# FFN sub-layers of a two-stream trunk: five x-only steps in place of seven, with the context tiles' norm, turn and modulation placed earlier

## The chip, the core and the metric

The kernel runs on one core of a Trainium2 chip. The metric is the device time of one execution in microseconds (us); the median of three runs of the kernel before is 2439.71 us. A difference of about 0.2% (4.9 us) is what such a measurement can tell from no change.

TensorE (PE in the rows, PEld for its weight loads) multiplies, VectorE (DVE) and ScalarE (ACT) do the element-wise work, GpSimd (POOL) computes reciprocal roots of variances, and SyncE (SP) issues most transfers. Each engine executes its own instructions in the order in which they are written and waits on semaphores.

## What is computed

Two layers, each an FFN, a token mixer and a second FFN, on 256 latent tokens `x` and 256 context tokens `ctx` that share every weight. The last FFN works on `x` alone. The part that the change touches is

```
def modulate(x, shift, scale):
    return layer_norm(x) * (1.0 + scale) + shift

def swiglu(h, w1, w3, w2):
    return (jax.nn.silu(h @ w1) * (h @ w3)) @ w2

def ffn_sublayer(s, mods, w1, w3, w2, lw, lb):
    shift, scale, gate = mods
    h = modulate(s, shift, scale)
    return layer_norm(DEEPNORM_ALPHA * s + 0.5 * gate * swiglu(h, w1, w3, w2), lw, lb)
```

with D_MODEL = 1024 and D_FF = 2816. It is called as `x = ffn_sublayer(x, ...)` and `ctx = ffn_sublayer(ctx, ...)` with the same weights.

## The kernel before

Six sub-layers are numbered i = 0 to 5: FFN, mixer, FFN, FFN, mixer, FFN. The text calls i = 0, 2 and 3 the first, second and third FFN; i = 5, the last, has `x` alone and isn't touched. The tokens are four tiles of 128: tiles 0 and 1 are `x`, tiles 2 and 3 are `ctx`.

**Units and steps.** Weights arrive in units of 128 x 1024 numbers (512 KB) through a ring of four buffers. For each unit ScalarE makes a rounded copy `wh` (line 568) and VectorE the remainder `wl` (line 955). TensorE then forms a product in three parts (lines 1537 to 1539), 8 slices of the inner dimension, so 24 matmuls for one unit. An FFN's first half takes one step for each of the 22 column blocks p of w1 and w3: unit u+2q is the block of w1 and unit u+2q+1 that of w3 in step q. The matmul's moving side is the modulated input `hh`, `hl`: 256 columns when a step takes one stream, 512 when it takes both.

**Which steps take what** (`ffn_steps`). The first HEAD = 7 blocks are formed for `x` alone, the next 15 for both streams, and last the 7 blocks that `ctx` lacks are loaded again and formed for `ctx` alone: 29 steps. In this way TensorE can begin an FFN before the context tiles are ready.

**The context tiles** are prepared in the `x`-only steps, one chain for each tile t = 2, 3:

- VectorE: `residual(i, 3)` at step 0 (second and third FFN only); `front(i, t)` applies the last sub-layer's norm (lines 1095, 1100) and takes the statistics of the new norm (1023, 1029), at the start of steps 1 and 3. In the first FFN there is nothing to finish, and the statistics alone are taken at steps 1 and 2.
- GpSimd: `rstd` makes scale and bias of the norm from the statistics (lines 886 to 893).
- ScalarE: `normalise(i, t)` writes `tB` (line 575) at the start of steps 3 and 5.
- TensorE: `turn(i, t)` transposes `tB` in 8 instructions (line 1614), between the two units of steps 3 and 5. It waits for `pre_norm`, the normalised tile.
- ScalarE: after the sigmoid of that step (line 676) `modulate(i, t)` and `high` (8 instructions of line 588, one of line 598) make `hh`.
- VectorE: `rest(i, t)` makes `hl` (line 1109), tile 2 at the start of step 4, tile 3 in step 6 between the two products of the gate (lines 1248 and 1254).

TensorE waits for `h_lo` of both context tiles ahead of the first step with both streams, step 7. ScalarE copies unit v+4 when unit v is done, so the weights run two steps ahead.

**The rest of an FFN** (`ada`, `take_gates`, `turned_mods` and their counterparts on TensorE) makes the next sub-layer's modulation from the 15 two-stream steps on, at step numbers given by `FFN_ADA`, by `gate_step` (12) and by 17 and 22. The second half (`down`) multiplies by w2, 22 units for each stream.

Of the kernel before, what the change touches and what calls it, by code (L numbers as in the profile page):

```python
# [33 lines left out]
NT = TOK // P  # L34
# [3 lines left out]
KF = FF // P  # L38
# [18 lines left out]

AR = 2

HEAD = 7  # L60
FFN_ADA = (0,) * HEAD + (2, 2, 2, 2, 0) * 3 + (0,) * HEAD
LAST_ADA = (1,) * KD + (0,) * (KF - KD)
N_FIRST = KD

# [53 lines left out]
def trunk(nc, io, out):  # L118
# [3 lines left out]
    with ctx:  # L122
# [134 lines left out]
        def htiles(i):  # L257

            return NT if i < SUBS - 1 else LT
# [298 lines left out]
        def _(act):  # L558
# [11 lines left out]
            def normalise(i, t):  # L570

                act.wait_ge(pre_rstd, pre0(i) + t + 1)
                if t >= LT:
                    act.wait_ge(h_lo, pre0(i) + t - LT + 1)
                A.activation(tB[:, t % 2], x[:, t], ACT.Identity, scale=mv[:, 1, t, 2:3],
                             bias=mv[:, 1, t, 3:4]).then_inc(pre_norm, 1)

            def modulate(i, t):

                act.wait_ge(mods_ready, 2 * (i + 1))  # L580
                if i == 0 and t == LT:
                    act.wait_ge(shift_ctx, 1)
                act.wait_ge(h_turned, pre0(i) + t + 1)
                b = h_bank(i, t)
                y = ps[:, b:b + 2].rearrange("p a n -> p (a n)").rearrange("p (k n) -> p k n", k=KD)
                s = t // LT
                for k in range(KD):
                    ins = A.activation(tB[:, t % 2, k * P:(k + 1) * P], y[:, k], ACT.Identity, scale=modT[:, i % 2, 1, k, s:s + 1],  # L588
                                       bias=modT[:, i % 2, 0, k, s:s + 1])
                ins.then_inc(h_mod, 1)  # L590
                act.wait_ge(h_mod, act_modulated(i, t))
                high(i, t)
# [71 lines left out]
            def ffn(i):  # L664
                u, m = AT["w13", i], ff0(i)
                B, steps = in_banks(i), ffn_steps(i)
                for q, (p, lo, hi) in enumerate(steps):
                    v, j = u + 2 * q, q % 2
                    if htiles(i) == NT and q in (3, 5):
                        normalise(i, 2 + q // 4)  # L670
                    if q >= len(steps) - TAIL:
                        stage(i, AT["w2", i], g, KF, q - (len(steps) - TAIL))
                    rounded(v + 4)
                    act.wait_ge(unit_done, v + 1)
                    act.wait_ge(ff_mul, m + q + 1)
                    A.activation(sgf[:, j, lo:hi], ps[:, B[2 * j], lo:hi], ACT.Sigmoid).then_inc(ff_sig, 1)  # L676
                    if htiles(i) == NT and q in (3, 5):
                        modulate(i, 2 + q // 4)
                    if i == 0:
                        tables(q)  # L680
                    rounded(v + 5)
                down(i, AT["w2", i], g, KF)
# [252 lines left out]
        def _(dve):  # L935
# [155 lines left out]
            def front(i, t):  # L1091

                a = tA[:, t % 2]
                dve.wait_ge(post_stat, post0(i - 1) + t + 1)
                link(V.scalar_tensor_tensor(out=a, in0=a, scalar=mv[:, 0, t, 0:1], in1=lnw[:], op0=ALU.subtract, op1=ALU.mult))
                dve.wait_ge(post_rstd, post0(i - 1) + t + 1)
                n = 2 if i == SUBS and t == 1 else 1
                for h in range(n):
                    w = slice(h * D // n, (h + 1) * D // n)
                    V.scalar_tensor_tensor(out=x[:, t, w], in0=a[:, w], scalar=mv[:, 0, t, 2:3], in1=lnb[:, w], op0=ALU.mult,  # L1100
                                           op1=ALU.add).then_inc(x_ready, 1)
                if i < SUBS and t < htiles(i):
                    dve.wait_ge(x_ready, post0(i - 1) + t + 1)
                    stats(x[:, t], 1, i, t, pre_stat)
# [119 lines left out]
            def ffn(i):  # L1224
                u, m = AT["w13", i], ff0(i)
                B, steps = in_banks(i), ffn_steps(i)
                n_ada, n = KD * len(chunks(i)), 0
                pace, gate_step = (FFN_ADA, 12) if i + 1 < SUBS else (LAST_ADA, 9)
                for q, (p, lo, hi) in enumerate(steps):
                    v, j = u + 2 * q, q % 2  # L1230
                    sgb = sgf[:, j, lo:hi]
                    if i == 0 and q == HEAD + 8 + DEPTH:
                        decay_logs()
                    if htiles(i) == NT:
                        if i == 0 and q in (1, 2):
                            dve.wait_ge(ctx_in, 16 * LT)
                            stats(x[:, 1 + q], 1, 0, 1 + q, pre_stat)
                        if i and q == 0:
                            residual(i, 3)
                        if i and q in (1, 3):  # L1240
                            front(i, 2 + q // 2)
                        if q == 4:
                            rest(i, 2)
                    if q >= len(steps) - TAIL:
                        stage(i, g, KF, q - (len(steps) - TAIL))
                    split(v + 4)
                    dve.wait_ge(ff_sig, m + q + 1)
                    V.tensor_tensor(sgb, sgb, ps[:, B[2 * j], lo:hi], ALU.mult).then_inc(ff_gate, 1)  # L1248
                    if htiles(i) == NT and q == 6:
                        rest(i, 3)  # L1250
                    split(v + 5)
                    dve.wait_ge(ff_gate, m + q + 1)
                    dve.wait_ge(unit_done, v + 2)
                    V.tensor_tensor(g[:, p, lo:hi], sgb, ps[:, B[2 * j + 1], lo:hi], ALU.mult).then_inc(ff_mul, 1)
                    if q == gate_step:
                        for st in range(streams(i)):
                            b0 = free_bank(i, st)
                            take_gates(i, st, (b0, b0 + 1))
                    if i + 1 < SUBS and q in (17, 22):
                        turned_mods(i, (q - 17) // 5)  # L1260
                    for _ in range(pace[q]):
                        ada(i, n)
                        n += 1
                assert n == n_ada
                down(i, AT["w2", i], g, KF)
# [266 lines left out]
        def _(pe):  # L1532
# [76 lines left out]
            def turn(i, t):  # L1609

                b = h_bank(i, t)
                pe.wait_ge(pre_norm, pre0(i) + t + 1)
                for k in range(KD):
                    ins = T.transpose(ps[:, b + k // 4, (k % 4) * P:(k % 4 + 1) * P], tB[:, t % 2, k * P:(k + 1) * P], ident[:])  # L1614
                ins.then_inc(h_turned, 1)
# [88 lines left out]
            def ffn(i):  # L1704
                u, m = AT["w13", i], ff0(i)
                B, src = in_banks(i), (hh, hl)
                gate_step = 12 if i + 1 < SUBS else 9
                if i % 3 == 2 and not both(i - 1):
                    turn(i, 0)
                    turn(i, 1)  # L1710
                pe.wait_ge(h_lo, pre0(i) + LT)
                for q, (p, lo, hi) in enumerate(ffn_steps(i)):
                    v, j = u + 2 * q, q % 2
                    if hi == TOK and lo == 0:
                        pe.wait_ge(h_lo, pre0(i + 1))
                    pe.wait_ge(ff_mul, m + q + 1)
                    form_a(v, B[2 * j], src, hi, n0=lo)
                    if htiles(i) == NT and q in (3, 5):
                        turn(i, 2 + q // 4)
                    if q == gate_step:  # L1720
                        for st in range(streams(i)):
                            b0 = free_bank(i, st)
                            ada_gates(i, st, (b0, b0 + 1))
                    if i + 1 < SUBS and q == 17:
                        pe.wait_ge(gate_ready, gate_halves(i + 1))
                        ada_turns(i, 0)
                    if i + 1 < SUBS and q == 22:
                        pe.wait_ge(mods_ready, 2 * i + 3)
                        ada_turns(i, 1)
                    form_a(v + 1, B[2 * j + 1], src, hi, n0=lo)  # L1730
                pe.wait_ge(gate_ready, gate_halves(i + 1))
                if i + 1 < SUBS:
                    pe.wait_ge(mods_ready, 2 * (i + 2))
                down(i, AT["w2", i], KF)
# [354 lines left out]
```

## Time and profile before

| | us |
|---|---|
| median of three runs (2438.8 to 2440.68) | 2439.71 |
| the profiled execution, its own time | 2442.21 |
| its span in the profile | 2440.4 |
| PE busy in the span | 2361.8 |
| DVE busy in the span | 1606.0 |
| ACT busy in the span | 930.2 |
| mean granted clock of TensorE | 0.988 of 2.4 GHz |

The span is what the trace covers; 1.8 us of the execution lie outside it. A busy share says how much of the span an engine had work in flight; matmuls overlap their successors, so the duration of one is longer than the distance to the next, and distances between starts tell how fast TensorE goes. Positions below are in us from the start of the span: the first FFN's first half begins at 42.57, the second's at 1056.45, and the third's lies at about 1434.

### The profile page before, as it was taken

The numbers are of one execution on the slowest core, as the hardware profiler recorded it, in microseconds if no ns is written. First come the engines' busy times: TensorE is split into PE (matmuls) and PEld (weight loads), VectorE is DVE, ScalarE is ACT, GpSimd is POOL, SyncE is SP. The second block draws the span as 40 slices with busy tenths as digits, with TensorE's granted clock in tenths as the row PEclk, the third lists the DMA queues.
The fourth block names the chain that finished last, engine by engine and source line by source line (L and its number), as shares of the span: only waits on it lengthen the run. The fifth ranks groups of instructions, "written<-read, shape, count | busy, mean of one in ns | idle before, by whom it ended". The sixth has DMA issues, their size and how long they took to land.

```text
span 2440.4 us, 33007 instructions
## 1 busy us (share of the span) xinstructions
PE 2361.8 (97%) x13244; PEld 2044.6 (84%) x13244; DVE 1606.0 (66%) x2128; ACT 930.2 (38%) x1373; POOL 126.9 (5%) x158
## 2 busy tenths in 40 slices
PE   6999999999999999999999999999999999997998
PEld 4888988998877888798889898889889886996996
DVE  7567658856378545686675786675687555677656
ACT  3422355432136222252224463224455224443443
POOL 1000001101100000010000110000010010000000
PEclk9999999999999999999999999999999999998999
DMA  8555655651133435345546475446555253774763
GB/s 297 158 166 176 190 194 171 175 180 60 51 108 84 146 104 163 122 139 164 172 154 204 170 223 168 161 158 201 184 180 184 81 149 84 235 239 152 222 203 125
DMA packets 466443, 396.31 MB, mean 162 GB/s; under 512 B 34148, under 2 KB 418292, under 8 KB 466036
## 3 DMA queue, kind: packets, MB, share of 16 engines
q1 hardware_dynamic: 450704, 386.98, 50.0%
q10 hardware_dynamic: 15588, 7.23, 1.1%
q8 instruction: 105, 1.72, 0.3%
q14 instruction: 46, 0.38, 0.0%
HBM read 392.99 MB, written 1.17 MB: 162 GB/s over the span
## 4 chain that ended last, share of the span: by engine, by line
PE 86%; DVE 8%; ACT 2%; issue 2%; DMA 1%; ACTq 0%; POOL 0%; SPq 0%; DVEq 0%
PE ps L1537 26%; PE ps L1539 26%; PE ps L1538 26%; DVE wl L955 2%; PE ps L1794 1%; PE ps L1872 1%; PE ps L1851 1%; PE ps L1960 1%; DVE st L1023 1%; ACT wh L568 1%; DMA araw<-in_ada_w 1%; PE ps L1579 1%; ACT tB L588 1%; PE ps L1614 1%; DVE hl L1109 1%
## 5 line engine op out<-in xcount | busy, mean ns | idle before, releaser
L955 DVE TENSOR_TENSOR wl<-raw,wh 128x1024 fp32r<-128x1024 f32 x560 | 682.1, 1221 | 604.6 <-ACT wh L568 603.3
L568 ACT ACTIVATE wh<-raw 128x1024 fp32r<-128x1024 f32 x560 | 591.7, 1059 | 1218.3 <-PE ps L1539 1161.2
L1537 PE MATMUL ps<-hh,wh 128*128 128x256 f32 (+1 forms) x2736 | 895.0, 327 | 16.2 <-DVE hl L1109 14.7
L1538 PE MATMUL ps<-hl,wh 128*128 128x256 f32 (+1 forms) x2736 | 886.9, 324 | 0.0
L1539 PE MATMUL ps<-hh,wl 128*128 128x256 f32 (+1 forms) x2736 | 886.8, 324 | 0.0
L1537 PEld LDWEIGHTS ps<-hh,wh 128*128 128x128 f32 x2736 | 523.2, 191 | 61.9 <-DVE hl L1109 10.5
L1538 PEld LDWEIGHTS ps<-hl,wh 128*128 128x128 f32 x2736 | 523.2, 191 | 41.5 <-issue 1.0
L1539 PEld LDWEIGHTS ps<-hh,wl 128*128 128x128 f32 x2736 | 523.0, 191 | 40.9
L970 DVE SCALAR_TENSOR_TENSOR acc<-araw,c,acc 128x1024 f32<-128x1024 f32 x210 | 258.9, 1281 | 49.8 <-DMA araw<-in_ada_w 48.0
L1537 PE MATMUL ps<-wh,stage_h_f 128*128 128x512 f32 x616 | 240.8, 391 | 2.0 <-DVE stage_l_f L1187 2.0
L1538 PE MATMUL ps<-wl,stage_h_f 128*128 128x512 f32 x616 | 239.8, 389 | 0.0
L1539 PE MATMUL ps<-wh,stage_l_f 128*128 128x512 f32 x616 | 239.8, 389 | 0.0
L1537 PEld LDWEIGHTS ps<-wh,stage_h_f 128*128 128x128 f32 x616 | 115.6, 188 | 28.1 <-DVE wl L955 4.4
L1539 PEld LDWEIGHTS ps<-wh,stage_l_f 128*128 128x128 f32 x616 | 115.6, 188 | 24.1
L1538 PEld LDWEIGHTS ps<-wl,stage_h_f 128*128 128x128 f32 x616 | 115.7, 188 | 23.5
L886 POOL TENSOR_SCALAR mv<-mv 128x1 f32<-128x1 f32 x35 | 34.7, 992 | 1451.6 <-DVE mv L1029 1451.5
L1537 PE MATMUL ps<-wh,hh 128*128 128x512 f32 x192 | 77.7, 405 | 3.9 <-DVE wl L955 3.8
L1539 PE MATMUL ps<-wh,hl 128*128 128x512 f32 x192 | 75.8, 395 | 0.0
L1538 PE MATMUL ps<-wl,hh 128*128 128x512 f32 x192 | 75.8, 395 | 0.0
L1187 DVE TENSOR_TENSOR stage_l_f<-g,stage_h_f 128x256 fp32r<-128x256 f32 x154 | 64.5, 419 | 0.0
L613 ACT ACTIVATE stage_h_f<-g 128x256 fp32r<-128x256 f32 x154 | 61.6, 400 | 0.0
L1248 DVE TENSOR_TENSOR sgf<-sgf,ps 128x256 f32<-128x256 f32 (+1 forms) x109 | 57.3, 525 | 0.6 <-ACT sgf L676 0.6
(185 smaller groups left out, 2269.2 us busy)
## 6 DMA issues: line engine op xcount, KB each, us to landing
raw<-in_ffa_w SPq DMA_DIRECT2D x204, 512.0 KB, 4.2
raw<-in_ffb_w SPq DMA_DIRECT2D x168, 512.0 KB, 4.0
raw<-in_mix_w_in SPq DMA_DIRECT2D x148, 512.0 KB, 4.1
araw<-in_ada_w SPq DMA_DIRECT2D x136, 512.0 KB, 5.0
raw<-in_ret_w_out SPq DMA_DIRECT2D x16, 512.0 KB, 4.4
raw<-in_na_fou_w_out SPq DMA_DIRECT2D x16, 512.0 KB, 3.9
raw<-in_mix_w_o SPq DMA_DIRECT2D x16, 512.0 KB, 3.5
raw<-in_ada_w SPq DMA_DIRECT2D x8, 512.0 KB, 5.2
```

What stands on the lines that cost most here:

```text
L568: A.activation(w_home(u)[0], raw[:, s, :], ACT.Copy).then_inc(w_rounded, 1)
L588: ins = A.activation(tB[:, t % 2, k * P:(k + 1) * P], y[:, k], ACT.Identity, scale=modT[:, i % 2, 1, k, s:s + 1], bias=modT[:, i % 2, 0, k ...
L613: A.activation(sh_[:, q % slots(i)], src[:, k0, half * SEQ:(half + 1) * SEQ], ACT.Copy).then_inc(stage_hi, 1)
L886: link(G.tensor_scalar(m[:, 1:2], m[:, 1:2], EPS, None, ALU.add))
L955: V.tensor_tensor(low, raw[:, s, :], f(high), ALU.subtract).then_inc(w_split, 1)
L970: ins = V.scalar_tensor_tensor(out=acc[:, st], in0=araw[:, m % AR], scalar=c, in1=acc[:, st], op0=ALU.mult, op1=ALU.add)
L1023: ins = V.bn_stats(st[:, which, t % 2, 6 * k:6 * k + 6], src[:, k * 512:(k + 1) * 512])
L1187: V.tensor_tensor(sl_[:, q % slots(i)], src[:, k0, half * SEQ:(half + 1) * SEQ], f(sh_[:, q % slots(i)]), ALU.subtract).then_inc(stage_lo, 1)
L1248: V.tensor_tensor(sgb, sgb, ps[:, B[2 * j], lo:hi], ALU.mult).then_inc(ff_gate, 1)
L1537: T.matmul(out, a[0], b[0], start=start, stop=False)
L1538: T.matmul(out, a[0], b[1], start=False, stop=False)
L1539: return T.matmul(out, a[1], b[0], start=False, stop=stop)
```

## The change

HEAD becomes 5. The three FFNs then have 5 steps with `x` alone, 17 with both streams and 5 with `ctx` alone, 27 in all; the step numbers of the modulation work follow HEAD. The context tiles' chain is placed anew: `front(i, 3)` at step 2 in place of 3, `normalise`, `turn` and `modulate` at steps 2 and 3 in place of 3 and 5, `rest(i, 2)` at step 3 in place of 4 and `rest(i, 3)` at step 4 in place of 6. `residual(i, 3)` and `front(i, 2)` stay at steps 0 and 1. The diff, cut to its core (the numbers of the modulation work, which keep their distance to HEAD, are shown for VectorE only):

```diff
-HEAD = 7
-FFN_ADA = (0,) * HEAD + (2, 2, 2, 2, 0) * 3 + (0,) * HEAD
+HEAD = 5
+FFN_ADA = (0,) * HEAD + (2, 2, 2, 2, 0) * 3 + (0,) * (KF - 15)
...
-                    if htiles(i) == NT and q in (3, 5):
-                        normalise(i, 2 + q // 4)
+                    if htiles(i) == NT and q in (2, 3):
+                        normalise(i, q)
...
-                    if htiles(i) == NT and q in (3, 5):
-                        modulate(i, 2 + q // 4)
+                    if htiles(i) == NT and q in (2, 3):
+                        modulate(i, q)
...
-                pace, gate_step = (FFN_ADA, 12) if i + 1 < SUBS else (LAST_ADA, 9)
+                pace, gate_step = (FFN_ADA, HEAD + 5) if i + 1 < SUBS else (LAST_ADA, 9)
...
-                        if i and q in (1, 3):
-                            front(i, 2 + q // 2)
-                        if q == 4:
+                        if i and q in (1, 2):
+                            front(i, 1 + q)
+                        if q == 3:
                             rest(i, 2)
...
-                    if htiles(i) == NT and q == 6:
+                    if htiles(i) == NT and q == 4:
                         rest(i, 3)
...
-                    if htiles(i) == NT and q in (3, 5):
-                        turn(i, 2 + q // 4)
+                    if htiles(i) == NT and q in (2, 3):
+                        turn(i, q)
```

What stands in a row on ScalarE in the second FFN, from the copy of the eighth weight unit on, with the semaphores that each instruction waits for. Before:

```order
L568 ACTIVATE wh<-raw 128x1024 [waits unit_done,loaded1]
L568 ACTIVATE wh<-raw 128x1024 [waits unit_done,loaded2]
L676 ACTIVATE sgf<-ps 128x256 [waits ff_mul,unit_done]
L568 ACTIVATE wh<-raw 128x1024 [waits unit_done,loaded3]
L575 ACTIVATE tB<-x_res,mv 128x1024 [waits h_lo,pre_rstd]
L568 ACTIVATE wh<-raw 128x1024 [waits unit_done,loaded0]
L676 ACTIVATE sgf<-ps 128x256 [waits ff_mul,unit_done]
L588 ACTIVATE tB<-ps,modT 128x128 [waits h_turned,mods_ready]
```

And in the changed kernel:

```order
L568 ACTIVATE wh<-raw 128x1024 [waits unit_done,loaded1]
L575 ACTIVATE tB<-x_res,mv 128x1024 [waits h_lo,pre_rstd]
L568 ACTIVATE wh<-raw 128x1024 [waits unit_done,loaded2]
L676 ACTIVATE sgf<-ps 128x256 [waits ff_mul,unit_done]
L588 ACTIVATE tB<-ps,modT 128x128 [waits h_turned,mods_ready]
L588 ACTIVATE tB<-ps,modT 128x128 x7
L598 ACTIVATE hh<-tB 128x8x128 [waits h_mod]
L568 ACTIVATE wh<-raw 128x1024 [waits unit_done,loaded3]
L575 ACTIVATE tB<-x_res,mv 128x1024 [waits h_lo,pre_rstd]
```

The norm of tile 2 (line 575) moved ahead of one sigmoid and two weight copies, and the norm of tile 3 now follows the modulation of tile 2 after one weight copy.

On TensorE, in the changed kernel, step 2 of the second FFN: the end of the step's first unit, the turn, and the start of its second unit.

```order
L1538 MATMUL ps<-hl,wh 128x256
L1539 MATMUL ps<-hh,wl 128x256
L1614 MATMUL ps<-ident,tB 128x128 [waits pre_norm]
L1614 MATMUL ps<-ident,tB 128x128 x7
L1537 MATMUL ps<-hh,wh 128x256 [waits w_split]
```

The same rows stood one step later before; the turn of tile 3 moved by two steps and now comes two units after this one.

On VectorE, the same FFN in the changed kernel, from the end of step 0: `front` of tile 2 in step 1 and the start of `front` of tile 3.

```order
L1254 TENSOR_TENSOR g<-sgf,ps 128x256 [waits unit_done,ff_gate]
L1095 SCALAR_TENSOR_TENSOR tA<-tA,mv,lnw 128x1024 [waits post_stat]
L1100 SCALAR_TENSOR_TENSOR x_res<-tA,mv,lnb 128x1024 [waits post_rstd,dve_step]
L1023 BN_STATS st<-x_res 128x6 [waits x_ready]
L1023 BN_STATS st<-x_res 128x6
L1029 BN_AGGR mv<-st 128x2 [waits dve_step]
L955 TENSOR_TENSOR wl<-raw,wh 128x1024 [waits w_rounded]
L1248 TENSOR_TENSOR sgf<-sgf,ps 128x256 [waits ff_sig]
L955 TENSOR_TENSOR wl<-raw,wh 128x1024 [waits w_rounded]
L1254 TENSOR_TENSOR g<-sgf,ps 128x256 [waits unit_done,ff_gate]
L1095 SCALAR_TENSOR_TENSOR tA<-tA,mv,lnw 128x1024 [waits post_stat]
```

Before, the four instructions of step 2 (lines 955, 1248, 955 and 1254 again) stood between the last two of these rows.

## Rows read from the trace of the kernel before

**Rows 1.** Busy time by engine, and the chain that ended last.

```profile
PE 2361.8 (97%) x13244; PEld 2044.6 (84%) x13244; DVE 1606.0 (66%) x2128; ACT 930.2 (38%) x1373; POOL 126.9 (5%) x158
...
PE 86%; DVE 8%; ACT 2%; issue 2%; DMA 1%; ACTq 0%; POOL 0%; SPq 0%; DVEq 0%
```

**Rows 2.** Timeline, ScalarE, second FFN: start, duration, work [idle before, releaser].

```profile
1071.21 1.06 ACT L568 ACTIVATE wh<-raw 128x1024 fp32r<-128x1024 f32 x1 [1.82 <-PE ps L1539]
...
1074.09 1.06 ACT L568 ACTIVATE wh<-raw 128x1024 fp32r<-128x1024 f32 x1 [1.55 <-PE ps L1539]
1075.06 1.23 ACT L575 ACTIVATE tB<-x_res,mv 128x1024 f32<-128x1024 f32 x1
1076.97 1.06 ACT L568 ACTIVATE wh<-raw 128x1024 fp32r<-128x1024 f32 x1 [0.69 <-PE ps L1539]
...
1078.20 2.89 ACT L588 ACTIVATE tB<-ps,modT 128x128 f32<-128x128 f32 x8
...
1082.09 1.04 ACT L568 ACTIVATE wh<-raw 128x1024 fp32r<-128x1024 f32 x1
1083.60 1.06 ACT L568 ACTIVATE wh<-raw 128x1024 fp32r<-128x1024 f32 x1 [0.47 <-PE ps L1539]
```

**Rows 3.** Timeline, ScalarE, first FFN, a step with both streams.

```profile
105.01 1.06 ACT L568 ACTIVATE wh<-raw 128x1024 fp32r<-128x1024 f32 x1 [4.38 <-PE ps L1539]
...
110.45 1.06 ACT L568 ACTIVATE wh<-raw 128x1024 fp32r<-128x1024 f32 x1 [3.90 <-PE ps L1539]
```

**Rows 4.** Timeline, TensorE, second FFN: turn of tile 2, start of step 7.

```profile
1076.71 1.03 PE L1614 MATMUL ps<-ident,tB 128*128 128x128 f32 x8
...
1099.82 0.50 PE L1537 MATMUL ps<-hh,wh 128*128 128x512 f32 x1 [1.06 <-DVE hl L1109]
```

**Rows 5.** Timeline, VectorE, second FFN: `front` of tile 2, first and last instruction.

```profile
1066.56 1.28 DVE L1095 SCALAR_TENSOR_TENSOR tA<-tA,mv,lnw 128x1024 f32<-128x1024 f32 x1
...
1070.51 0.21 DVE L1029 BATCH_NORM_AGGREGATE mv<-st 128x2 f32<-128x12 f32 x1
```

**Rows 6.** Timeline, GpSimd: last instruction of tile 2's norm, first, second, third FFN.

```profile
57.33 0.24 POOL L893 TENSOR_SCALAR mv<-mv 128x1 f32<-128x1 f32 x1
...
1073.42 0.23 POOL L893 TENSOR_SCALAR mv<-mv 128x1 f32<-128x1 f32 x1
...
1450.29 0.23 POOL L893 TENSOR_SCALAR mv<-mv 128x1 f32<-128x1 f32 x1
```

**Rows 7.** Timeline, first FFN's turn of tile 2 on TensorE.

```profile
65.17 1.03 PE L1614 MATMUL ps<-ident,tB 128*128 128x128 f32 x8
```

**Rows 8.** Timeline, ScalarE, third FFN, copy released by step 2's first unit.

```profile
1448.12 1.06 ACT L568 ACTIVATE wh<-raw 128x1024 fp32r<-128x1024 f32 x1 [1.82 <-PE ps L1539]
```

**Rows 9.** Stretches: length; busy PE, PEld, DVE, ACT, POOL; TensorE clock; DMA share, GB/s.

```profile
567.20:569.20 2.00, 0.00 (x0) 0.00 (x0) 1.97 (x4) 0.00 (x0) 0.00 (x0) 1.00 0.00 0
570.40:573.40 3.00, 3.00 (x8) 2.34 (x8) 2.21 (x3) 1.85 (x3) 0.00 (x0) 0.50 0.03 11
1003.70:1006.50 2.80, 0.01 (x1) 0.00 (x0) 1.54 (x3) 2.69 (x7) 0.00 (x0) 1.00 0.03 10
1007.20:1010.20 3.00, 3.00 (x8) 2.30 (x7) 2.93 (x5) 3.00 (x6) 0.00 (x0) 0.50 0.54 184
1100.00:1103.00 3.00, 3.00 (x14) 2.43 (x15) 1.50 (x2) 0.00 (x0) 0.00 (x0) 1.00 0.72 212
```

**Rows 10.** Timeline, TensorE at half clock: last FFN's turns and first matmuls.

```profile
2230.55 3.68 PE L1614 MATMUL ps<-ident,tB 128*128 128x128 f32 x16 [11.51 <-ACT tB L575]
2239.38 0.58 PE L1537 MATMUL ps<-hh,wh 128*128 128x256 f32 x1 [5.16 <-DVE hl L1109]
...
2242.75 0.28 PE L1537 MATMUL ps<-hh,wh 128*128 128x256 f32 x1
```

**Rows 11.** Timeline, TensorE, first FFN: first matmul, first at full clock.

```profile
42.57 0.55 PE L1537 MATMUL ps<-hh,wh 128*128 128x256 f32 x1 [5.59 <-DVE hl L1109]
...
47.83 0.35 PE L1537 MATMUL ps<-hh,wh 128*128 128x256 f32 x1
```

More of the change, by code:

```diff
@@ L1258, in ffn @@
                             take_gates(i, st, (b0, b0 + 1))
-                    if i + 1 < SUBS and q in (17, 22):
-                        turned_mods(i, (q - 17) // 5)
+                    if i + 1 < SUBS and q in (HEAD + 10, HEAD + 15):
+                        turned_mods(i, (q - HEAD - 10) // 5)
                     for _ in range(pace[q]):
@@ L1706, in ffn @@
                 B, src = in_banks(i), (hh, hl)
-                gate_step = 12 if i + 1 < SUBS else 9
+                gate_step = HEAD + 5 if i + 1 < SUBS else 9
                 if i % 3 == 2 and not both(i - 1):
@@ L1723, in ffn @@
                             ada_gates(i, st, (b0, b0 + 1))
-                    if i + 1 < SUBS and q == 17:
+                    if i + 1 < SUBS and q == HEAD + 10:
                         pe.wait_ge(gate_ready, gate_halves(i + 1))
                         ada_turns(i, 0)
-                    if i + 1 < SUBS and q == 22:
+                    if i + 1 < SUBS and q == HEAD + 15:
                         pe.wait_ge(mods_ready, 2 * i + 3)
```

## The prediction, as it was put on record

> **What bounds the kernel now.** I read the page first, for the engine that sets the end: PE is busy for 97% of the span and makes up 86% of the chain that ended last [rows 1]. So time is won only where TensorE gets less to do or waits less, and anything that makes TensorE wait is paid in full. Then the timelines of the three FFNs' first steps, engine by engine, to see how the context tiles' chain lies beside TensorE's work; last the stretches in which TensorE had stood idle, for what its clock did.
>
> How fast TensorE goes: ScalarE copies a weight unit as soon as TensorE has finished the unit four before it, so the distance of two such copies is a unit's time. With `x` alone it is 1074.09 to 1076.97, 2.88 us for 24 matmuls or 120 ns each [rows 2]; with both streams 105.01 to 110.45, 5.44 us or 227 ns each [rows 3]. A turn of 8 transposes costs TensorE 1083.60 - 1076.97 - 2 x 2.88 = 0.87 us [rows 2]. Ahead of step 7 TensorE waits 1.06 us for the low part of tile 3 [rows 4].
>
> **The steps with both streams.** In each of three FFNs the change takes away 4 units with `x` alone and 4 with `ctx` alone, 8 x 2.88 = 23.04 us, and adds 4 units with both streams, 4 x 5.44 = 21.76 us. That is 1.28 us less for an FFN, 3.84 us in all, on the path. With them go four 512 KB loads, four copies and four remainders from each FFN; these lie beside TensorE's work (DVE 66%, ACT 38% busy [rows 1]) and are worth nothing. The numbers of the modulation work move with HEAD and keep their neighbours.
>
> The gain is what a matmul costs beside its columns: 2 x 120 - 227 = 13 ns for each merged pair, 96 pairs an FFN. The Trainium skill ("TensorE: Matmul & The Clock Gate", Back-to-back issue gap) gives the distance of isolated matmuls as columns over 2.4 plus 2.5 ns. By that a merged pair saves 2.5 ns, and the three FFNs 0.7 us instead of 3.84, which would put my sum 3 us higher; the rows' distances differ from it (120 against 109, 227 against 216), and I go by the rows.
>
> **The turn of tile 2.** It now stands after the first unit of step 2, that is the fifth unit, two units earlier than before. The turn before started at 1076.71, behind the seventh unit [rows 4], so the fifth ended at 1076.71 - 2 x 2.88 = 1070.95. What must be ready is the normalised tile. Its chain doesn't move: VectorE's `front` of tile 2 runs from 1066.56 to 1070.72 [rows 5], straight behind step 0, and stays there; GpSimd ends tile 2's norm at 1073.65 [rows 6]; ScalarE needs 1.23 us for the norm [rows 2], so it ends at 1074.88. TensorE stands for 1074.88 - 1070.95 = 3.93 us. Behind the waiting turn all of TensorE's queue stands, the next unit first; nothing can hide it. Before, the norm ran from 1075.06 to 1076.29, behind a weight copy, and was over 0.4 us ahead of the turn.
>
> In the third FFN the fifth unit's end shows by the copy at 1448.12 [rows 8], 0.26 us behind it as in the second (1071.21 against 1070.95), so 1447.86; GpSimd ends at 1450.52 [rows 6], the norm at 1451.75: 3.89 us. In the first FFN nothing is left of an earlier sub-layer: the turn at 65.17 [rows 7] puts the fifth unit's end at 59.41, and GpSimd is done at 57.57 [rows 6], the norm by 59.1 even behind a weight copy. No wait there.
>
> **The turn of tile 3** comes two units behind the first. Counted from the start T of tile 2's turn, TensorE is there at T + 0.87 + 5.76 = T + 6.63. ScalarE must by then have done: copy and sigmoid (1.23 us, from 1076.97 to 1078.20), modulation and high part of tile 2 (3.89, 1078.20 to 1082.09), a weight copy (0.97, 1074.09 to 1075.06) and the norm (1.23) [rows 2]. In the first FFN the copy starts 0.26 behind T, and the norm ends at T + 7.58: TensorE waits 0.95 us. In the second and third it can start at T; the norm ends at T + 7.3 and the wait would be some 0.65 us, if TensorE goes at full clock. VectorE's `front` of tile 3, now straight behind step 1, takes 4.2 us and GpSimd 2.9 more [rows 5, 6], ready at about T + 5.7: not last.
>
> **The clock.** Where TensorE stood still for 2 us and 2.8 us (from 567.2 and from 1003.7) the clock was granted at 1.00 in the pause and at 0.50, 1.2 GHz of 2.4, soon after it had started again [rows 9]. After the wait of 1.06 us that ends at 1099.82 it reads 1.00 [rows 4, 9], so a wait of that size in the first FFN costs no more than itself. Pauses of 3.9 us are longer than both, so I take half clock after each. What it costs: TensorE's records at half clock are 16 transposes in 3.68 us, 1.84 for a turn in place of 0.87, and 16 matmuls in 3.37 us (2239.38 to 2242.75), 211 ns in place of 120 [rows 10]. Full clock came back 3.37 us after the restart there, and 5.26 us after it in the first FFN (42.57 to 47.83) [rows 11]. The turn loses 0.97; of the 1.53 to 3.42 us left the share 1 - 120/211 = 0.43 is lost, 0.66 to 1.47. So 1.6 to 2.4 us, 2.04 in the middle, between the two rows, as neither is nearer. It takes the place of the 0.65 us at tile 3's turn: modulation starts at T + 2.1 and the norm ends at T + 8.2, when TensorE gets there at T + 8.3 or later.
>
> **The wait ahead of the first step with both streams** stays as it is. It hangs on the last `x`-only step: when its first unit is done, ScalarE copies and takes the sigmoid, VectorE multiplies, then makes the low part. From a turn of tile 3 at T3, ScalarE is done with that tile and one copy at about T3 + 6.0 and is next asked at T3 + 0.87 + 5.76 + 0.26 = T3 + 6.9. It is in time by 0.9 us, so the 1.06 us come again.
>
> **The sum.** First FFN -1.28 + 0.95 = -0.33; second -1.28 + 3.93 + 2.04 = +4.69; third -1.28 + 3.89 + 2.04 = +4.65. Together +9.0 us, with the clock's ends +8.2 and +9.8. It is made against the profiled execution (span 2440.4, own time 2442.21), which would become about 2451.2. That execution is 2.5 us above the median of the runs; a difference carries over, so the median goes from 2439.7 to **2448.7 us**, slower by 0.37%.
>
> **Rivals.** (1) The wait is there, but the clock isn't lowered, since the two pauses seen stand in other work. Then the tile 3 waits count: -3.84 + 0.95 + 3.93 + 3.89 + 2 x 0.65 = +6.2, 2445.9. Against it speak both rows.
>
> (2) Not slower: TensorE finds tile 2 normalised. This is the place between the fifth and sixth units, and the point from which it decides is 1070.95, or 1447.86 in the third FFN. It needs the chain through VectorE, GpSimd and ScalarE 3.9 us sooner than the rows, by a `front` that starts sooner or by `x`-only units that start later against it. Then -3.84 + 0.95 = -2.9 us, 2436.8, within 0.2%. Speaking for it: in the first FFN just this is so. Against it: the order of VectorE up to `front` of tile 2 is unchanged, and the end of residual, front and statistics is fixed by work that the change doesn't touch. If the tile 3 wait were hidden too, it would be -3.84, 2435.9, still within 0.2%; only if the 1.06 us ahead of the first both-stream step went as well in all three FFNs would it be -7.0, 2432.7, and I see nothing that takes it away.
>
> (3) More than the sum: ScalarE falls behind by more than the 0.9 us that it has to spare before the last `x`-only step, as two modulations now come in a row, or the low clock lasts longer than the longest row. Each us beyond goes straight into the wait for the low part, in up to three FFNs: 1 to 1.3 us each makes +12 to +13, 2451.7 to 2452.7.
>
> **Chances.** A measurement of this kernel can tell about 0.2% (4.9 us) from no change. The forecast 0.64, with its own range 2447 to 2450.5 (the clock's ends and a microsecond of spread between runs); rival 1 0.10; rival 3 0.12; rival 2 0.12 within 0.2%, and 0.02 for the still faster end. So slower 0.86, same 0.12, faster 0.02. The range 2444.9 to 2452.5 reaches from rival 1 less a microsecond to most of rival 3 and leaves out rival 2.
>
> **What would show it.** In the changed kernel's timeline TensorE's turn (line 1614) in the second and third FFN should carry an idle of about 3.9 us released by ScalarE's line 575, and take 1.8 us rather than 1; the granted clock should read 0.50 for some 3 to 5 us around it. In the first FFN tile 3's turn should wait about 1 us, tile 2's not at all. In the table of waits, TensorE for line 575 should grow from 11.5 us in one wait to about 20 in four. The wait for line 1109 should stay near 1.06 in each of the three. The PE matmuls with 512 columns should keep 227 ns and be 96 more in each FFN. I am wrong if line 575 of tile 2 ends before TensorE's fifth unit does, if the clock stays at 1.00 after the pauses, or if another wait shows up in the steps with both streams.

## The result, and the profile after

| | before | after |
|---|---|---|
| median of 9 runs each, us | 2439.71 | 2446.95 |
| lowest and highest | 2436.89, 2442.45 | 2446.03, 2448.88 |
| span of the profiled execution | 2440.4 | 2444.5 |

The changed kernel is slower: ratio 1.0031, interval 1.0022 to 1.0040, 7.2 us by the medians. Timed a second time beside other runs of the kernel before, it gave 1.0037 (1.0023 to 1.0051), 8.05 us (below).

The page after: span; busy time by engine; the chain that ended last (both against [rows 1]).

```profile
span 2444.5 us, 32347 instructions
...
PE 2359.2 (97%) x12956; PEld 2032.4 (83%) x12956; DVE 1591.8 (65%) x2104; ACT 917.7 (38%) x1355; POOL 127.6 (5%) x158
...
PE 84%; DVE 10%; ACT 2%; issue 2%; DMA 1%; ACTq 0%; POOL 0%; SPq 0%; DVEq 0%
```

TensorE has 288 matmuls fewer, the 96 of each FFN that the merging saves, and is busy 2.6 us less; yet the span is longer. So it stands still more. The table of waits tells for whom. After:

```profile
PE ps L1614 <- ACT tB L575: 20.0, 4, 11.5
PE ps L1537 <- DVE hl L1109: 14.7, 6, 5.6
```

Before, the same two groups:

```profile
PE ps L1537 <- DVE hl L1109: 14.7, 6, 5.6
PE ps L1614 <- ACT tB L575: 11.5, 1, 11.5
```

(Us in total, times, longest.) The turns waited once, in the last FFN, and now wait four times, for 8.5 us more. The wait for `hl` is what it was. Where the three new ones stand, and the one ahead of the first both-stream step, shows in TensorE's timeline of the changed kernel:

```profile
67.36 1.09 PE L1614 MATMUL ps<-ident,tB 128*128 128x128 f32 x8 [0.83 <-ACT tB L575]
...
1072.92 1.97 PE L1614 MATMUL ps<-ident,tB 128*128 128x128 f32 x8 [3.89 <-ACT tB L575]
...
1081.11 1.09 PE L1614 MATMUL ps<-ident,tB 128*128 128x128 f32 x8
...
1091.90 0.50 PE L1537 MATMUL ps<-hh,wh 128*128 128x512 f32 x1 [1.06 <-DVE hl L1109]
...
1454.13 1.14 PE L1614 MATMUL ps<-ident,tB 128*128 128x128 f32 x8 [3.82 <-ACT tB L575]
...
1462.31 1.04 PE L1614 MATMUL ps<-ident,tB 128*128 128x128 f32 x8
```

In the first FFN tile 3's turn waits, in the second and third tile 2's. What releases it in the second FFN is this chain, GpSimd's last step of the norm and then ScalarE's:

```profile
1071.37 0.23 POOL L893 TENSOR_SCALAR mv<-mv 128x1 f32<-128x1 f32 x1
...
1071.63 1.24 ACT L575 ACTIVATE tB<-x_res,mv 128x1024 f32<-128x1024 f32 x1 [4.31 <-POOL mv L893]
```

VectorE's `front` of tile 2 lies ahead of it from 1064.51 to 1068.67, as long a way as in [rows 5, 6]. All of it stands 2.05 us earlier than before, and this execution entered the FFN 2.06 us earlier (1054.39 against 1056.45); within the FFN nothing of the chain has moved. Only TensorE comes to it two units sooner.

TensorE's clock in the changed kernel, in the columns of [rows 9]: the end of the second FFN's pause, the time behind it, and the return to full clock; then the same for the third FFN.

```profile
1070.00:1071.00 1.00, 0.00 (x0) 0.00 (x0) 1.00 (x2) 0.00 (x0) 0.92 (x2) 1.00 0.23 82
1072.90:1076.10 3.20, 3.18 (x15) 3.18 (x16) 3.13 (x5) 2.30 (x6) 0.38 (x1) 0.50 0.57 166
1077.00:1078.00 1.00, 1.00 (x11) 1.00 (x10) 0.06 (x1) 0.97 (x4) 0.83 (x3) 1.00 0.08 24
...
1453.00:1454.00 1.00, 0.00 (x0) 0.00 (x0) 0.96 (x2) 1.00 (x2) 0.00 (x0) 1.00 1.08 323
1454.10:1455.00 0.90, 0.87 (x9) 0.87 (x9) 0.90 (x1) 0.90 (x2) 0.00 (x0) 1.00 0.73 207
1455.10:1458.40 3.30, 3.30 (x18) 3.30 (x17) 3.10 (x6) 3.19 (x10) 1.39 (x2) 0.50 0.31 90
```

It reads 0.50 for 3.3 to 3.4 us after each pause, from the restart on in the second FFN and from 0.9 us behind it in the third; so the third FFN's turn took 1.14 us and not 1.8. At full clock tile 3's turn starts 6.63 us after tile 2's (0.87 for the turn, 2 x 2.88 for two units); here 1081.11 - 1072.92 = 8.19 and 1462.31 - 1454.13 = 8.18. So half clock costs 1.56 and 1.55 us.

**The balance.** I cut both executions at four events on TensorE. A is the stretch from the first FFN's first matmul to tile 2's turn in the first mixer, B from there to the second FFN's first matmul, C from there to tile 2's turn in the second mixer, and D from there to the last FFN's first matmul.

| stretch | holds | before | after | difference |
|---|---|---|---|---|
| A | first FFN | 402.35 | 402.50 | +0.15 |
| B | first mixer | 611.53 | 609.33 | -2.20 |
| C | second and third FFN | 776.97 | 785.56 | +8.59 |
| D | second mixer | 405.96 | 403.50 | -2.46 |

In C, merging gives -2 x 1.28. The copies of a both-stream step stand 5.44 us apart in the changed kernel too:

```profile
169.04 1.06 ACT L568 ACTIVATE wh<-raw 128x1024 fp32r<-128x1024 f32 x1 [3.90 <-PE ps L1539]
174.48 1.06 ACT L568 ACTIVATE wh<-raw 128x1024 fp32r<-128x1024 f32 x1 [4.38 <-PE ps L1539]
```

From the start of the last matmul before a wait to the start of the turn it is 4.16 and 4.09 us, where 0.12 is normal, so the pauses cost 4.04 and 3.97; the clock costs 1.56 and 1.55. That makes +8.56, measured +8.59. The change doesn't touch B and D. They differ with TensorE's clock in the mixers, to which I come back at the end; that is why the two spans differ by only 4.1 us.

A is +0.15 where -1.28 + 0.98 = -0.30 was due. It begins with the kernel's start at half clock, which differs from execution to execution: from the first matmul to tile 2's turn the change takes 17.19 us in this one and 16.04 in the other that was traced. From tile 2's turn on A takes 385.31 us in both; before, from the same place, 379.75 + 2 x 2.88 = 385.51. That is -0.20.

### The profile page after: what moved, and what is told of

Same layout as the page of the kernel before. It is cut to its first block, busy times and chain, and to the rows that moved or that the text cites. A ratio compares the mean times of both kernels' runs of the same rounds, so it can differ in the third digit from the quotient of the medians.

```text
span 2444.5 us, 32347 instructions
## 1 busy us (share of the span) xinstructions
PE 2359.2 (97%) x12956; PEld 2032.4 (83%) x12956; DVE 1591.8 (65%) x2104; ACT 917.7 (38%) x1355; POOL 127.6 (5%) x158
## 4 chain that ended last, share of the span: by engine, by line
PE 84%; DVE 10%; ACT 2%; issue 2%; DMA 1%; ACTq 0%; POOL 0%; SPq 0%; DVEq 0%
PE ps L1537 26%; PE ps L1539 25%; PE ps L1538 25%; DVE wl L955 2%; PE ps L1794 1%; DVE st L1023 1%; DMA araw<-in_ada_w 1%; PE ps L1872 1%; PE ps L1960 1%; ACT wh L568 1%; PE ps L1614 1%; PE ps L1851 1%; PE ps L1579 1%; ACT tB L588 1%; DVE tA L1095 1%
## 5 line engine op out<-in xcount | busy, mean ns | idle before, releaser
L955 DVE TENSOR_TENSOR wl<-raw,wh 128x1024 fp32r<-128x1024 f32 x548 | 667.5, 1222 | 622.9 <-ACT wh L568 621.8
L568 ACT ACTIVATE wh<-raw 128x1024 fp32r<-128x1024 f32 x548 | 579.1, 1059 | 1228.7 <-PE ps L1539 1200.9
L1537 PE MATMUL ps<-hh,wh 128*128 128x256 f32 (+1 forms) x2640 | 881.7, 334 | 16.2 <-DVE hl L1109 14.7
L1538 PE MATMUL ps<-hl,wh 128*128 128x256 f32 (+1 forms) x2640 | 873.1, 331 | 0.0
L1539 PE MATMUL ps<-hh,wl 128*128 128x256 f32 (+1 forms) x2640 | 873.1, 331 | 0.0
L1537 PEld LDWEIGHTS ps<-hh,wh 128*128 128x128 f32 x2640 | 507.0, 192 | 65.5 <-DVE hl L1109 10.5
L1538 PEld LDWEIGHTS ps<-hl,wh 128*128 128x128 f32 x2640 | 507.2, 192 | 45.0 <-issue 1.0
L1539 PEld LDWEIGHTS ps<-hh,wl 128*128 128x128 f32 x2640 | 506.4, 192 | 44.5
L588 ACT ACTIVATE tB<-ps,modT 128x128 f32<-128x128 f32 x152 | 54.9, 466 | 5.0 <-PE ps L1614 4.3
```

The lines of the kernel that those rows point to most:

```text
L568: A.activation(w_home(u)[0], raw[:, s, :], ACT.Copy).then_inc(w_rounded, 1)
L955: V.tensor_tensor(low, raw[:, s, :], f(high), ALU.subtract).then_inc(w_split, 1)
L1537: T.matmul(out, a[0], b[0], start=start, stop=False)
L1538: T.matmul(out, a[0], b[1], start=False, stop=False)
L1539: return T.matmul(out, a[1], b[0], start=False, stop=stop)
```

## Experiments

Every kernel stands beside its own runs of the kernel before: the chain alone and the two with borrowed numbers beside a median of 2442.92 (14 runs), the other four beside 2442.50 (19 runs). Ratios go by these. A ratio within 0.2% of 1 says little by itself, so the reading rests on the stretch C, of which each kernel has one trace (the change two). "C" is the stretch of the two FFNs defined above, in which the change itself takes 785.56.

**The change once more**, unaltered, for its spread.

> The changed kernel again, on the same chip as the others of this group, for their comparison and for the places that differ between executions. My theory: the stretch from the second FFN's first matmul to the second mixer's turn of tile 2 comes out at 785.6 us again, up to 0.9 us more where the clock falls earlier in a pause; the two mixers differ by 2 us either way from execution to execution, as their own pauses bring half clock in one and not in the other. A rival for the latter, that the change itself makes the mixers 2 us faster each, expects them as in the first trace: 609.3 and 403.5 us.

Measured: 2450.55 us (4 runs), ratio 1.0037 (1.0023 to 1.0051); C 785.62, 0.06 from the first time. The pauses are 3.87 and 3.82 us.

**The chain forward alone.** The context tiles' work stands where the change puts it, but seven blocks go through with `x` alone (against the changed kernel):

```
-HEAD = 5
+HEAD = 7
```

> The context tiles' chain placed as in the change, but HEAD left at 7. My theory: the loss comes from the chain's place alone. The turn of tile 2 waits 3.9 us and brings 1.6 us of half clock in the second and third FFN, tile 3's turn waits 1.0 us in the first, and the 1.06 us wait ahead of the first step with both streams goes in all three, as the low parts are now ready two steps early: +1.0 + 2 x 5.5 - 3.2 = +8.8 us, about 2448.5 us. The rival, that the steps with both streams cost the time (a slower pace or a new wait there), expects the same work as before less the 3.2 us: 2436.5 us.

Measured: 2450.45 us (4 runs), ratio 1.0039 (1.0024 to 1.0055); C 786.21. Moving the chain forward is by itself as slow as the whole change. Its TensorE timeline has the same pauses:

```profile
1075.14 1.44 PE L1614 MATMUL ps<-ident,tB 128*128 128x128 f32 x8 [3.88 <-ACT tB L575]
...
1456.23 1.97 PE L1614 MATMUL ps<-ident,tB 128*128 128x128 f32 x8 [3.82 <-ACT tB L575]
```

and its waits are

```profile
PE ps L1614 <- ACT tB L575: 20.0, 4, 11.5
PE ps L1537 <- DVE hl L1109: 11.5, 3, 5.6
```

Three of the six waits for `hl` are gone, the 1.06 us ahead of the first both-stream step: with two more `x`-only steps behind it, the chain is done in time. So moving the chain forward does gain something, 1.06 us of idle and some 0.3 around it in each FFN; but the change takes away the two steps that this needs, and has the 1.28 us of merging instead. The turns of the third FFN are 9.04 us apart here instead of 8.2: the clock was at 0.50 already in the last 1.6 us of the pause, and stayed there until 1461.4.

```profile
1453.60:1454.60 1.00, 0.00 (x0) 0.00 (x0) 1.00 (x2) 0.00 (x0) 0.90 (x2) 1.00 0.39 137
1454.60:1456.20 1.60, 0.00 (x0) 0.00 (x0) 1.56 (x3) 1.26 (x2) 0.23 (x1) 0.50 0.99 291
1456.20:1461.40 5.20, 5.17 (x24) 5.17 (x25) 4.09 (x6) 4.26 (x11) 2.07 (x4) 0.50 0.39 109
```

With 8.21 in the second FFN, C comes out as 4.04 + 3.97 + 1.58 + 2.41 - 2 x 1.36 = +9.3 against before; it is +9.24.

**Tile 2's norm with tile 0's numbers.** In the second and third FFN ScalarE's norm of tile 2 doesn't wait for GpSimd, only for the tile itself:

```
-                act.wait_ge(pre_rstd, pre0(i) + t + 1)
+                borrow = i in (2, 3) and t == 2
+                if borrow:
+                    act.wait_ge(x_ready, post0(i - 1) + t + 1)
+                else:
+                    act.wait_ge(pre_rstd, pre0(i) + t + 1)
...
+                w = 0 if borrow else t
```

The scale and bias of tile `w` are then read in place of tile `t`'s, so the values of `ctx` are wrong.

> The change, but in the second and third FFN the norm of tile 2 takes tile 0's scale and bias and waits for the finished x of tile 2 instead of GpSimd's results: GpSimd's part of the chain, 2.9 us, is out of it. The values of ctx are wrong for it. If tile 2's norm is all that stands in the way, this is the price of the two pauses: 2 x 5.5 us less than the change, near 2437. My theory reads the chain of tile 3 too: with no pause at tile 2's turn TensorE is at tile 3's turn 6.6 us later, near 1077.6 on the old clock, while tile 3's norm can't end before about 1081.3 (front behind step 1, GpSimd, ScalarE). So a wait of 3.7 us with half clock appears there in both FFNs in place of the one taken away, and the time stays within 1 us of the change's: 2447.

Measured: 2449.24 us (5 runs), ratio 1.0032 (1.0019 to 1.0045); C 786.30. Tile 2's wait is gone and nothing is gained. TensorE, second FFN:

```profile
1070.99 1.03 PE L1619 MATMUL ps<-ident,tB 128*128 128x128 f32 x8
...
1082.00 1.97 PE L1619 MATMUL ps<-ident,tB 128*128 128x128 f32 x8 [4.22 <-ACT tB L580]
```

The pause has moved to tile 3, 4.22 us here and 4.16 in the third FFN in place of 3.89 and 3.82, with half clock behind it; C is 0.7 us longer for it (786.30 against 785.56). Behind tile 2's chain stands that of tile 3, `front` behind `front` on VectorE, and without a pause ahead of it that is late in its turn.

**Both tiles' norms with borrowed numbers**, the same edit with `t >= 2`, tile 3 taking tile 1's numbers.

> As the last one, but tile 3 too takes another tile's scale and bias (tile 1's) in the second and third FFN and waits only for its finished x. The values of ctx are wrong for it. My theory: no pause is left but some 1 us at tile 3's turn in each of the three FFNs, where ScalarE's own work ends last, and the clock stays up; what is left is the price of the steps themselves: -3.84 + 3 x 1.0 = -0.9 us, 2438.8. The rival, that the steps with both streams cost time, expects it above 2441.

Measured: 2439.73 us (10 runs), ratio 0.9990 (0.9981 to 1.0000); C 776.42. Now the pauses and half clock are gone and the second FFN looks like the first:

```profile
1071.36 1.04 PE L1619 MATMUL ps<-ident,tB 128*128 128x128 f32 x8
...
1078.96 1.09 PE L1619 MATMUL ps<-ident,tB 128*128 128x128 f32 x8 [0.83 <-ACT tB L580]
```

With the order of the steps and all the merging of the change in place, this takes 9.1 us out of C. The loss lies in how late the two tiles' norms come, behind their statistics on VectorE and their scale and bias on GpSimd, and in nothing else that C shows. It measures the merging as well: C is 0.55 us below before, 0.28 an FFN, and -1.28 + 0.98 gives -0.30. The Trainium skill ("TensorE: Matmul & The Clock Gate", Back-to-back issue gap) has isolated matmuls at columns over 2.4 plus 2.5 ns apart; by that, as an estimate, C would be 2 x (-0.24 + 0.98) = 1.5 us above before. The trace doesn't agree, and the measurement decides.

**The pause filled.** The change, with 32 matmuls of 256 columns ahead of tile 2's turn in the second and third FFN, so that TensorE works while it waits:

```
+                    if htiles(i) == NT and q == 2 and i:
+                        pe.wait_ge(post_stat, post0(i - 1) + 3)
+                        for n in range(32):
+                            T.matmul(ps[:, h_bank(i, 2), 0:SEQ], hh[:, 0, 0:P],
+                                     hh[:, 0, 0:SEQ], start=True, stop=True)
```

> The change, with 32 matmuls of 256 columns (3.8 us at full clock) into the bank of tile 2's turn, ahead of that turn, in the second and third FFN; the turn overwrites what they leave. They take up the pause, so the wait isn't shorter, but TensorE works through it. My theory: the clock stays at 1.00, which gives back the 1.56 us that the trace of the change shows in each of the two, while tile 3's turn, which the slow stretch had covered, now waits 0.6 us: 2 x (1.56 - 0.6) = 1.9 us below the change, 2445. From the second FFN's first matmul to the turn of tile 2 in the second mixer (785.56 us in the change, 776.97 before) 783.7. The rival, that the slow turn is the price of the wait itself and not of the clock, expects no gain: 785.6.

A first form had these matmuls read `wh`, which ScalarE may overwrite meanwhile; there is no time of it.

Measured: 2447.28 us (7 runs), ratio 1.0023 (1.0013 to 1.0034); C 783.94, 1.6 less than in the change. TensorE, and the clock in a stretch behind the first turn:

```profile
1072.94 4.00 PE L1721 MATMUL ps<-hh 128*128 128x256 f32 x32
1076.97 1.09 PE L1614 MATMUL ps<-ident,tB 128*128 128x128 f32 x8
...
1084.29 1.09 PE L1614 MATMUL ps<-ident,tB 128*128 128x128 f32 x8 [0.48 <-ACT tB L575]
```

```profile
1077.00:1080.20 3.20, 3.20 (x28) 3.20 (x29) 3.13 (x5) 3.17 (x8) 0.43 (x1) 1.00 0.59 168
```

With work in the pause the clock stays at 1.00, and then TensorE stands 0.48 us for tile 3's norm (0.47 in the third FFN); the two turns are 7.32 and 7.31 us apart, 0.69 and 0.68 more than 6.63. This is the prediction's first rival made on purpose: the delay stays, half clock goes. Tile 2's turn stands 18.53 us behind the FFN's first matmul in both kernels, so what differs comes behind it. Half clock is a cost of its own, of 1.56 less the 0.69 that it hides: 2 x 0.87 = 1.7 us, measured 1.6. The ratios of this kernel and of the change overlap; what tells them apart is C.

**The remainder first.** The kernel before, with VectorE's `rest` of tile 3 at the start of step 6 and no longer between the gate's products:

```
                         if q == 4:
                             rest(i, 2)
+                        if q == 6:
+                            rest(i, 3)
...
-                    if htiles(i) == NT and q == 6:
-                        rest(i, 3)
```

> The kernel before, HEAD 7, with one thing moved: VectorE makes the low part of tile 3 at the start of step 6, before the weight remainder and the gate product of that step, not after them. The high part has been there for 2.5 us by then. My theory: the wait of 1.06 us ahead of the first step with both streams, which the change left as it was, hangs only on this place in VectorE's order, and goes in all three FFNs: 3 x 1.1 = 3.3 us less, 2436.4, and 776.97 - 2.2 = 774.8 us from the second FFN's first matmul to the second mixer's turn of tile 2. The rival, that the gate product of step 6, now 1.2 us later, becomes the bound, expects no gain.

Measured: 2437.08 us (11 runs), ratio 0.9981 (0.9972 to 0.9990); C 774.18 against 776.97. The first both-stream step starts without a wait:

```profile
1095.35 1.22 DVE L1109 TENSOR_TENSOR hl<-tB,hh 128x1024 fp32r<-128x1024 f32 x1
...
1096.92 0.40 PE L1537 MATMUL ps<-hh,wh 128*128 128x512 f32 x1
```

It saves 1.4 us in each of the two FFNs, where the idle in the trace was 1.06. So this wait costs TensorE some 0.3 us beyond the idle that is shown; at the turns it was 0.15.

**Six steps.** The kernel before with HEAD = 6: tile 2 is turned in step 3, that is behind the seventh unit as before, tile 3 one step later, its norm straight behind tile 2's modulation on ScalarE, and its `rest` in step 4; the modulation work's numbers follow HEAD. The core of it:

```
-HEAD = 7
+HEAD = 6
...
-                    if htiles(i) == NT and q in (3, 5):
-                        modulate(i, 2 + q // 4)
+                    if htiles(i) == NT and q in (3, 4):
+                        modulate(i, q - 1)
+                    if htiles(i) == NT and q == 3:
+                        normalise(i, 3)
...
-                        if i and q in (1, 3):
-                            front(i, 2 + q // 2)
+                        if i and q in (1, 2):
+                            front(i, 1 + q)
...
-                    if htiles(i) == NT and q in (3, 5):
-                        turn(i, 2 + q // 4)
+                    if htiles(i) == NT and q in (3, 4):
+                        turn(i, q - 1)
```

> A version that should beat both: HEAD 6, with tile 2's turn back in step 3, where its norm is ready, and tile 3's in step 4; front of tile 3 at step 2 as in the change; the norm of tile 3 straight behind the modulation of tile 2, ahead of a weight copy; low part of tile 3 in step 4, a step and a half before it is needed. My theory: half of the steps' gain (0.64 us an FFN), no wait at either turn, no wait ahead of the first step with both streams (1.1 us an FFN): 3 x 1.75 = 5.2 us less than before, 2434.5, and 776.97 - 3.5 = 773.5 us over the stretch named above. If ScalarE, with two modulations and three weight copies close together, falls behind, a wait of about 1 us at tile 3's turn or ahead of step 6 takes back a part: 2437.

Measured: 2434.87 us (6 runs), ratio 0.9971 (0.9959 to 0.9983); C 773.52. It beats both kernels. TensorE, second FFN, the two turns and the first matmul of the first both-stream step:

```profile
1075.35 1.03 PE L1616 MATMUL ps<-ident,tB 128*128 128x128 f32 x8
...
1082.25 1.04 PE L1616 MATMUL ps<-ident,tB 128*128 128x128 f32 x8
...
1091.75 0.40 PE L1539 MATMUL ps<-hh,wh 128*128 128x512 f32 x1
```

No wait is printed here. The turns are 6.90 and 6.85 us apart and not 6.63. Where the 0.25 us lie shows between them, at the first unit of step 4 (TensorE, then VectorE):

```profile
1078.97 0.28 PE L1541 MATMUL ps<-hh,wl 128*128 128x256 f32 x1
1079.28 0.39 PE L1539 MATMUL ps<-hh,wh 128*128 128x256 f32 x1
...
1078.81 0.41 DVE L1256 TENSOR_TENSOR g<-sgf,ps 128x256 f32<-128x256 f32 x1
```

Ahead of that unit TensorE waits on `ff_mul`, until VectorE's last gate product of step 2 has read the bank. That product ends at 1079.22, and at 1454.38 in the third FFN, 0.06 us ahead of the unit each time (1079.28, 1454.44). It is late because `front` of tile 3 now stands in step 2. No run moved it, so this cause is read from the trace and the code, not tried.

Per FFN that is -0.64 for one merged step, -1.36 for the wait, and +0.25: -1.75, two of them -3.5, measured -3.45.

## Why the prediction held, and where it was off

The forecast was 2448.7 us in a range of 2444.9 to 2452.5; the time is 2446.95. The time alone doesn't speak for the forecast against the first rival: 2446.95 is 1.75 us from the one and 1.05 from the other's 2445.9, and the two times that the change was measured differ by about as much (+7.2 and +8.05 us). The trace decides between them, and it shows the forecast's mechanism. The steps:

- **The merged steps, -1.28 us an FFN: held.** The pace of a both-stream step is 5.44 us as before, there are 96 matmuls fewer in each FFN, and the kernel with both norms borrowed measures -0.28 where -0.30 was due.
- **The pause at tile 2's turn, 3.93 and 3.89 us: held.** 3.89 and 3.82 of idle, and 4.04 and 3.97 with what surrounds it. The fixed chain with TensorE's earlier arrival was all that it needed.
- **The wait at tile 3's turn in the first FFN, 0.95: held,** 0.83 of idle, 0.98 lost.
- **No wait at tile 3's turn while half clock hides it: held;** and without half clock 0.69 and 0.68 were lost (0.48 and 0.47 of idle), where I had 0.65.
- **The wait of 1.06 us ahead of step 5: held** in all three FFNs.
- **Half clock, 2.04 us each: this is the step that was off,** by its size. It cost 1.56 and 1.55, just under the low end of 1.6. I took the middle between a return to full clock 3.37 us after the restart, of the last FFN, and one 5.26 us after it, of the first FFN's start [rows 10, 11]. The second is no neighbour of this case: TensorE had not worked at all before it. Here the clock read 1.00 through nearly all of the pause and was low for 3.3 to 3.4 us after it, as in the last FFN's row, which was the nearer one. With 1.56 in place of 2.04 the sum is +8.0, and with the 0.1 us or so around each of the three waits +8.3. The third FFN of the chain alone, with 2.41, shows that the size isn't fixed and that the forecast's high end can be reached. By the Trainium skill ("TensorE: Matmul & The Clock Gate", HAM oscillation) a wait between bursts makes the next burst start slow, and that costs the time at the lower rate times one less the ratio of the rates; as an estimate, 3.3 x 0.5 = 1.6 and 3.4 x 0.5 = 1.7 us. The trace agrees within 0.15 us (1.56 and 1.55).
- **"A difference carries over" from the profiled execution: not from one pair of executions.** C rose by 8.59 us and the spans by 4.1, as the mixers went faster in that execution. The medians rose by 7.2 and 8.05 us; their intervals (5.4 to 9.8 and 5.6 to 12.5 us) hold the +8.3.

**The mixers.** Two stretches of them in the kernel before,

```profile
560.00:620.00 60.00, 57.48 (x299) 50.31 (x299) 34.99 (x64) 19.21 (x30) 8.79 (x8) 0.97 0.13 36
1000.00:1015.00 15.00, 12.04 (x51) 9.56 (x50) 12.19 (x19) 7.78 (x14) 0.00 (x0) 0.89 0.53 157
```

and in the changed one:

```profile
560.00:620.00 60.00, 57.48 (x307) 50.71 (x306) 35.14 (x64) 19.20 (x30) 8.79 (x8) 1.00 0.12 36
1000.00:1015.00 15.00, 12.04 (x58) 9.79 (x57) 11.94 (x19) 7.78 (x14) 0.00 (x0) 1.00 0.56 168
```

TensorE is busy for the same time, with fewer matmuls done where the clock is lower (299 against 307), and the pauses of 2 to 3 us are the same; but in one execution half clock follows and in the other it doesn't. In the change run again the first of these stretches has it:

```profile
560.00:620.00 60.00, 57.49 (x299) 50.41 (x298) 35.07 (x64) 19.20 (x30) 8.79 (x8) 0.97 0.12 36
```

and there B is 611.41, as before the change (611.53). Over the whole of B half clock comes twice in the execution before (560 to 575, 995 to 1010), once in that of the change (770 to 785, clock 0.89) and twice in its repetition; in the kernel with the remainder first it comes once, and B is 609.85. So the -2.2 us of B are not the change's doing. In stretch D, up to the wait of 11.5 us that ends it, half clock comes three times in both executions, but lasts about 14 us in all in that before and 10 in that after (405.96 and 403.50 us). In the other kernels D takes 402.22 us without any (the filled pause), 403.47 and 404.15 with 7 us of it (the borrowed tile 2 and the repeated change), 405.56 with 10 (six steps) and 405.77 to 407.33 with 14. The -2.5 us of D go with the clock too; as the same order of steps has D at 404.15 and, with both norms borrowed, at 405.77, they are hardly the change's doing, though one trace of the kernel before can't settle it. The counts also show that my reading of [rows 9] was too firm: that half clock follows a pause of 2 to 2.8 us was so in the one execution I had, not in each.

**Rivals.** The first, waits without half clock, is excluded by the granted clock: half clock followed the long pause in 8 of 8 cases (twice each in the change, its repetition, the chain alone and the borrowed tile 2). The second, not slower, is what the kernel with both norms borrowed does, 0.9990: it needed both tiles' chains sooner. Nearly the whole of the loss hangs on that point, as the prediction placed it; but it spoke of tile 2 alone, and the borrowed tile 2 shows that this would have brought nothing. Behind an earlier tile 2, tile 3 would have stood 4.2 us. The third, ScalarE behind by more than it has to spare, didn't come: the wait for `hl` is unchanged.

## What to carry to other kernels

When a consumer is moved forward, write down for each link of the chain before it when it ends, and set the last end against the consumer's new arrival; then do it for the next chain of the same kind, since it becomes the next bound. Merging two narrow steps into a wide one saves only what an instruction costs beside its columns, here 13 ns a pair and 1.28 us an FFN, and a single pause of 4 us with half clock behind it outweighs it four times. The gain that was to be had lay elsewhere: take away the small wait that stood in the way before (one instruction placed earlier, 0.9981), and shorten the head only as far as the chain is ready for it (six steps, 0.9971).

## What was not expected of the hardware

- The same pause of 2 to 3 us in the same work is followed by half clock in one execution and not in another; after 3.8 to 4.2 us it was there each time. Between the change's two executions one such stretch more goes with 2.1 us in B (609.33 and 611.41), and B and D together differ by 4.7 us between the two executions that are shown first, more than half of what the change costs.
- How long half clock lasts is not fixed by the pause: 3.3 to 3.4 us behind the restart in the change, once 5.2 us behind it and begun 1.6 us ahead of it (the chain alone, third FFN, 2.41 us lost in place of 1.56).
- Taking away a wait of 1.06 us of idle gains about 1.4 us (776.97 - 774.18 us for two).
